# Hybrid decoder step on 8 cores: normed rows transposed by DMAs from SP in place of TensorE and ScalarE

### Which function is being tuned?

```python
def _rms(x, g):
    xf = x.astype(jnp.float32)
    y = xf * lax.rsqrt(jnp.mean(xf * xf, axis=-1, keepdims=True) + EPS)
    return (y * g.astype(jnp.float32)).astype(x.dtype)

def _layer(x, c, conv_buf, h0, pool_buf, ffn_buf, pos0, ...):
    mod = jnp.einsum('bd,de->be', jax.nn.silu(c), w_ada) + b_ada
    sh1, sc1, ga1, sh2, sc2, ga2 = jnp.split(mod[:, None, :], 6, axis=-1)
    h = _rms(x, g_pre1) * (1 + sc1) + sh1
    u = jnp.einsum('btd,de->bte', h, w_in)
    xb = u[..., :LRU_W]; gb = u[..., LRU_W:2 * LRU_W]; pb = u[..., 2 * LRU_W:]
    xc, new_conv = _causal_dwconv(xb, conv_buf, w_conv, b_conv)
    hr, h_last = _rglru(xc, h0, w_a, b_a, w_i, b_i, lam)
    lru_out = hr * jax.nn.gelu(gb)
    pz, new_pool = _multiscale_pool(pb, pool_buf, pos0)
    ...                                   # pz: grouped matmul, times pool_scale
    m = jnp.einsum('bte,ed->btd', jnp.concatenate([lru_out, pz], axis=-1), w_out)
    x = x + ga1 * _rms(m, g_post1)
    h2 = _rms(x, g_pre2) * (1 + sc2) + sh2
    up = jnp.einsum('btd,df->btf', h2, w_up)
    upc, new_ffn = _causal_dwconv(up, ffn_buf, w_fconv, b_fconv)
    f = jax.nn.gelu(upc[..., :D_FF]) * upc[..., D_FF:]
    f = jnp.einsum('btf,fd->btd', f, w_down)
    x = x + ga2 * _rms(f, g_post2)
```

### What was edited?

All 34 transposes of normed rows become transposing DMAs that SP issues (`turn1` into `hT`, `turn2` into `h2T`), between its loads and spills; TensorE's `T`, ScalarE's `evT`, the identity and the banks' waits go. VectorE evacuates modulation parts 2 and 3 later in iteration 0, their two broadcasts and part 4 move into iteration 1, and the weights of part 3 are loaded ahead of `w_out`. The sample's rows stay in `xn` between the first norm and the residual, with their own rows of G1 and SC2 in `xn` and `SC1`; the sample's W comes after U(0), and its second transpose passes through `mixT` and 8 small ScalarE copies. Part 5 has a row buffer of its own. The last Dn is done in two halves, each evacuated and stored by itself.

```diff
-def turns(k):
-
-    both = [(1, k + 1, 0), (1, k + 1, 1), (2, k - 1, 0), (2, k - 1, 1), (1, k + 1, 2), (1, k + 1, 3), (2, k - 1, 2), (2, k - 1, 3)]
-    return [(n, t, i) for n, t, i in both if has(t, i)]
-
-
-TURN = {key: n + 1 for n, key in enumerate(key for k in range(-1, NT + 1) for key in turns(k))}
+def turned(kind, k, i):
+
+    return 2 * (kind - 1) + i % 2, 16 * (2 * k + i // 2 + 1)
...
+        h2raw = at("h2raw", 7680, [128, 14 + 8 * HC + 2], BF16)
+        h2T = h2raw[:, 14:14 + 8 * HC].rearrange("p (c n) -> p c n", c=8)
...
+        g2row = at("g2row", 104000, [128, 1024])
...
+        G1s = xn[:, 1, :]
+        SC2s = SC1
...
+        def x1_rows(k, i):
+
+            return xn[:, 0, :] if k == NPT else xr[:, i % 2, :]
...
                 if q < 2:
-                    need(a_T, max(TURN[1, k, i] for i in range(nsub(k))))
-                    if k == 1:
-                        need(a_bc, 3)
+                    for i in range(nsub(k) - min(2, nsub(k)), nsub(k)):
+                        n, cnt = turned(1, k, i)
+                        need(d_t[n], cnt)
                     need(v_rw, sub(k - 2, 3) + 1)
...
-            def T(key):
-                kind, k, i = key
-                n = TURN[key]
-                need(a_id, 1)
...
-                tb = turn_bank(n)
-                slot = 2 * (kind - 1) + i % 2
-                for c in range(8):
-                    ins = pe.transpose(out=tb[:, c * 128:(c + 1) * 128], in_=hb[:, slot, c * 128:(c + 1) * 128], identity=identb[:])
-                ins.then_inc(p_T, 1)
...
+                if i == NS - 1:
+                    for half in range(2):
+                        for j in range(NJ):
+                            wd = wdA[:, j, :] if j < NWA else wdB[:, j - NWA, :]
+                            ins = pe.matmul(ps[:, r + half, :], lhsT=fT[:, j, i * 128:(i + 1) * 128], rhs=wd[:, half * 512:(half + 1) * 512],
+                                            start=(j == 0), stop=(j == NJ - 1))
+                        ins.then_inc(p_D, 1)
+                    return
...
-            for key in turns(-1):
-                T(key)
             shift_in(0)
-            for k in range(NT + 1):
-                if k < NT:
-                    Q(k, 0)
-                    Q(k, 1)
-                    if k == 0:
-                        shift_in(1)
-                    gates(k, 0)
-                    Q(k, 2)
-                    gates(k, 1)
-                    Q(k, 3)
-                    gates(k, 2)
-                    P(k, 0)
-                    P(k, 1)
-                    gates(k, 3)
-                    P(k, 2)
-                    P(k, 3)
-                    if k == 0:
-                        ada(2)
-                        bcast(2)
-                        ada(3)
-                        bcast(3)
-                    if k == 1:
-                        ada(5)
+            for k in range(NT):
+                Q(k, 0)
+                Q(k, 1)
+                if k == 0:
+                    shift_in(1)
+                gates(k, 0)
+                if k == 1:
+                    bcast(2)
+                Q(k, 2)
+                gates(k, 1)
+                if k == 1:
+                    bcast(3)
+                Q(k, 3)
+                gates(k, 2)
+                P(k, 0)
+                P(k, 1)
+                gates(k, 3)
+                if k == 1:
+                    ada(4)
+                P(k, 2)
+                P(k, 3)
+                if k == 0:
+                    ada(2)
+                if k == 1:
+                    ada(5)
                 for i in range(4):
                     if has(k - 1, i):
                         W(k - 1, i)
-                if k < NT:
-                    first = [key for key in turns(k) if key[2] < 2]
-                    rest = [key for key in turns(k) if key[2] >= 2]
-                    for key in first:
-                        T(key)
-                    for g in range(4):
-                        Z(k, g)
-                    for key in rest:
-                        T(key)
+                for g in range(4):
+                    Z(k, g)
                 if k == 0:
-                    ada(4)
+                    ada(3)
             shift_up()
-            for n in range(4):
+            U(0)
+            W(NPT, 0)
+            for n in range(1, 4):
                 U(n)
-            T((2, NPT, 0))
             for n in range(4, NU):
                 U(n)
...
-            def evT(key):
-                kind, k, i = key
-                if not has(k, i):
-                    return
-                n = TURN[key]
-                act.wait_ge(p_T, n)
-                src = turn_bank(n).rearrange("p (c t) -> p c t", c=8)
-                if kind == 1:
-                    need(p_P, 4 * k)
-                    act.copy(out=hT[:, :, i * 128:(i + 1) * 128], in_=src).then_inc(a_T, 1)
-                elif k < NPT:
-                    need(p_ada, 6)
-                    c0 = 2 + k * TM + i * 128
-                    act.copy(out=h2T[:, :, c0:c0 + 128], in_=src).then_inc(a_T, 1)
-                else:
-                    need(g_ms, 1)
-                    dst = h2T[:, :, HS:HB].rearrange("p c (s w) -> p c s w", w=10)
-                    for c in range(8):
-                        ins = act.copy(out=dst[:, c, :, 2:10], in_=src[:, c, :].rearrange("p (s w) -> p s w", w=8))
-                    ins.then_inc(a_T, 1)
+            def sample_in():
+
+                n, cnt = turned(2, NPT, 0)
+                act.wait_ge(d_t[n], cnt)
+                need(g_ms, 1)
+                dst = h2T[:, :, HS:HB].rearrange("p c (s w) -> p c s w", w=10)
+                for c in range(8):
+                    ins = act.copy(out=dst[:, c, :, 2:10], in_=mixT[:, c, 0:128].rearrange("p (s w) -> p s w", w=8))
+                ins.then_inc(a_sm, 1)
...
+            def resF_last():
+
+                i = NS - 1
+                r = d_bank(i)
+                act.wait_ge(p_D, NS)
+                need(v_F, i - 1)
+                c = ch.inc(act.activation(out=rt2[:, i % 2, 0:512], in_=ps[:, r, :], func=AF.Square, accum_out=stat(S_F, i)))
+                act.wait_ge(a_ch, c)
+                c = ch.inc(act.activation(out=stat(S_F, i + 1), in_=stat(S_F, i), func=AF.Identity, scale=1.0 / D, bias=EPS))
+                act.wait_ge(p_D, NS + 1)
+                act.wait_ge(a_ch, c)
+                c = ch.inc(act.activation(out=rt2[:, i % 2, 512:1024], in_=ps[:, r + 1, :], func=AF.Square, accum_out=stat(S_F, i)))
+                act.wait_ge(a_ch, c)
+                c = ch.inc(act.activation(out=stat(S_F, i), in_=stat(S_F, i), func=AF.Ln, scale=1.0 / D, bias=stat(S_F, i + 1)))
+                act.wait_ge(a_ch, c)
+                act.activation(out=stat(S_F, i), in_=stat(S_F, i), func=AF.Exp, scale=-0.5).then_inc(a_rF, 1)
...
                 evQ(k, 1)
                 tanh(k, 0)
+                if k == 1:
+                    spread(2, G1)
                 evQ(k, 2)
                 tanh(k, 1)
+                if k == 1:
+                    spread(3, SC2)
                 evQ(k, 3)
...
-                if k == 0:
-                    spread(2, G1)
-                    spread(3, SC2)
-                evT((1, k + 1, 0))
-                evT((1, k + 1, 1))
                 norm2(k - 1, 0)
                 norm2(k - 1, 1)
                 sqW(k - 1, 2)
                 norm1(k + 1, 2)
                 sqW(k - 1, 3)
-                evT((2, k - 1, 0))
-                evT((2, k - 1, 1))
                 for g in range(4):
                     evZ(k, g)
                 norm2(k - 1, 2)
                 norm2(k - 1, 3)
-                evT((1, k + 1, 2))
-                evT((1, k + 1, 3))
...
-                    need(d_ms[i % 2], 32)
+                    need(d_ms[i % 2], (32, 16)[i])
                     need(p_bc, 3)
-                v.scalar_tensor_tensor(out=rt[:, i % 2, :], in0=bank2(w_bank(k, i)), scalar=stat(S_W, s), in1=G1[:], op0=ALU.mult, op1=ALU.mult).then_inc(v_rw, 1)
+                v.scalar_tensor_tensor(out=rt[:, i % 2, :], in0=bank2(w_bank(k, i)), scalar=stat(S_W, s), in1=G1s if k == NPT else G1[:], op0=ALU.mult, op1=ALU.mult).then_inc(v_rw, 1)
                 v.wait_ge(v_rw, s + 1)
-                v.wait_ge(d_xr[i % 2], 16 * (2 * k + i // 2 + 1))
-                v.tensor_tensor(out=xr[:, i % 2, :], in0=rt[:, i % 2, :], in1=xr[:, i % 2, :], op=ALU.add).then_inc(v_x1, 1)
+                if k < NPT:
+                    v.wait_ge(d_xr[i % 2], 16 * (2 * k + i // 2 + 1))
...
-                if k == 0:
-                    ev_ada(2)
-                    ev_ada(3)
                 if k == 1:
+                    ev_ada(4)
                     ev_ada(5)
...
                 n2(k - 1, 0)
                 n2(k - 1, 1)
+                if k == 0:
+                    ev_ada(2)
...
                 n1(k + 1, 3)
+                if k == 0:
+                    ev_ada(3)
                 n2(k - 1, 2)
                 n2(k - 1, 3)
```

(178 more changed lines are left out.)

40 lines of the change are left out of this document (9 added, 31 removed).

### What did one profiled run look like?

The page is one execution under the profiler, slowest core; times in us unless marked ns, Lnnn a source line. Parts: engine busy times, 40 slices in busy tenths (PEclk is TensorE's granted clock), DMA queues, the critical chain, the costliest instruction groups (busy, mean ns, idle before and its releaser), DMA issues.

```text
span 938.9 us, 13391 instructions; the slowest of 8 cores (931.4 to 938.9 us)
## 1 busy us (share of the span) xinstructions
PE 756.0 (81%) x3924; PEld 362.5 (39%) x3924; DVE 563.8 (60%) x868; ACT 480.9 (51%) x894; POOL 217.1 (23%) x293
## 2 busy tenths in 40 slices
PE   0467464963973973847999999999999999999996
PEld 0143112421431432523545454544545444444442
DVE  0046143668498597675788888888888872322222
ACT  1246313747777766665566666666666651111111
POOL 1001211212131132211343434434344330000000
PEclk9969555995895995869899999999999999999998
DMA  9999745024214313068941212121221125232321
GB/s 187 177 186 169 131 59 131 1 92 138 87 46 135 117 45 114 24 160 226 166 91 25 46 23 46 23 46 26 43 38 31 32 55 195 89 135 90 125 101 67
DMA packets 24632, 87.26 MB, mean 93 GB/s; under 512 B 2128, under 2 KB 2524, under 8 KB 23792
## 3 DMA queue, kind: packets, MB, share of 16 engines
q0 software_dynamic: 10544, 35.52, 23.1%
q1 hardware_dynamic: 13644, 49.66, 15.6%
q10 hardware_dynamic: 372, 1.22, 0.4%
HBM read 102.39 MB, written 19.53 MB: 130 GB/s over the span
## 4 chain that ended last, share of the span: by engine, by line
PE 64%; DMA 13%; DVE 11%; issue 6%; ACT 4%; another core or an unknown queue 1%; DVEq 1%; POOL 0%; ACTq 0%; POOLq 0%; SPq 0%
PE ps L502 34%; PE ps L517 17%; DMA sb_stage<-w_ada 9%; PE ps L400 5%; DVE sb_pAB L925 3%; PE ps L355 2%; PE ps L468 2%; DVE sb_rt L1008 1%; DMA sb_xr<-xs 1%; DVE sb_xc L986 1%; DMA sb_xn<-xp 1%; DMA x1scr<-sb_xr 1%; PE ps L353 1%; PE ps L442 1%
## 5 line engine op out<-in xcount | busy, mean ns | idle before, releaser
L502 PE MATMUL ps<-sb_h2T,sb_wu 128*128 128x512 bf16 (+1 forms) x1760 | 336.3, 354 | 6.1 <-ACT sb_h2T L632 6.1
L502 PEld LDWEIGHTS ps<-sb_h2T,sb_wu 128*128 128x128 bf16 x1760 | 166.7, 98 | 174.9 <-issue 6.5
L748 ACT ACTIVATE sb_acc<-ps,sb_beff,sb_vecs 128x510 f32<-128x510 f32 x176 | 134.4, 778 | 78.8 <-PE ps L502 76.3
L1046 DVE SCALAR_TENSOR_TENSOR sb_acc<-ps,sb_vecs,sb_acc 128x510 f32<-128x510 f32 (+1 forms) x220 | 143.0, 667 | 48.3 <-ACT sb_acc L748 48.1
L1219 POOL TENSOR_TENSOR sb_fT<-sb_acc 128x510 bf16<-128x510 f32 (+1 forms) x110 | 122.4, 1114 | 199.0 <-ACT sb_acc L752 143.8
L1050 DVE SCALAR_TENSOR_TENSOR sb_acc<-ps,sb_vecs,sb_acc 128x510 f32<-128x510 f32 (+1 forms) x220 | 136.4, 662 | 0.0
L517 PE MATMUL ps<-sb_wdA,sb_fT 128*128 128x512 bf16 x612 | 134.9, 379 | 0.0
L1062 DVE SCALAR_TENSOR_TENSOR sb_rt<-ps,sb_stats,sb_G 128x1024 f32<-128x1024 f32 x17 | 21.8, 1283 | 117.5 <-ACT sb_stats L582 117.5
L468 PE MATMUL ps<-sb_identb,sb_hb 128*128 128x128 bf16 x272 | 34.0, 303 | 72.0 <-DVE sb_hb L1022 36.9
L517 PEld LDWEIGHTS ps<-sb_wdA,sb_fT 128*128 128x128 bf16 x612 | 59.9, 98 | 72.2
L759 ACT ACTIVATE sb_rt<-ps 128x1024 f32<-128x1024 f32 x17 | 17.4, 1024 | 129.9 <-PE ps L517 129.9
(11 more groups left out here) (124 smaller groups left out, 815.5 us busy)
## 6 DMA issues: line engine op xcount, KB each, us to landing
sb_stage<-w_ada POOLq DMA_DIRECT2D x6, 2048.0 KB, 38.4
sb_wu<-w_up POOLq DMA_DIRECT2D x22, 512.0 KB, 5.3
x1scr<-sb_xr SPq DMA_DIRECT2D x17, 512.0 KB, 2.6
sb_x1l<-x1scr SPq DMA_DIRECT2D x17, 512.0 KB, 4.0
sb_xr<-xp SPq DMA_DIRECT2D x16, 512.0 KB, 5.2
yp<-sb_x1l SPq DMA_DIRECT2D x16, 512.0 KB, 2.9
sb_xn<-xp SPq DMA_DIRECT2D x13, 512.0 KB, 4.6
sb_wdA<-w_down POOLq DMA_DIRECT2D x1, 4608.0 KB, 33.2
```

What stands on the lines that cost most here:

```text
L502: ins = pe.matmul(ps[:, 2 * (n % 4) + h, 0:N], lhsT=wu[:, j % 4, kk, h, :], rhs=h2T[:, kk, c0:c0 + N], start=(kk == 0), stop=(kk == 7))
L748: act.activation(out=u_acc(n, h), in_=u_ps(n, h, 0), func=AF.Identity, scale=v_ffn(h, j, 2), bias=bias).then_inc(a_acc, 1)
L1046: c[h] = ch.inc(v.scalar_tensor_tensor(out=a, in0=u_ps(n, h, 1), scalar=v_ffn(h, j, 1), in1=a, op0=ALU.mult, op1=ALU.add))
```

### How fast was the old version?

| | us |
|---|---|
| median of 3 runs | 939.74 (938.52 to 941.68) |
| the profiled execution's own time | 940.41 |
| span of its slowest core, in the profile | 938.9 (others from 931.4) |
| TensorE busy | 756.0 (81%) |
| VectorE busy | 563.8 (60%) |
| ScalarE busy | 480.9 (51%) |
| GpSimd busy | 217.1 (23%) |
| first part, up to the sample rows in U | 0 to 447 |
| U, then Dn | 447 to about 805, to about 931 |

### What was predicted before the run?

Up to about 447 us no engine is at its limit; TensorE waits at hand-overs. Gains 14 + 9 + 1 less 6 make 18, with some 3 us for badly hidden transposes: 15 to 22 gained, 920 us, range 898 to 942.

### Did it help?

New time over old: 1.0781, so slower.

The changed kernel takes 1012.77 us (median of 4 runs, 1009.67 to 1017.86) against 939.64 us (also of 4): ratio 1.0781, interval 1.0733 to 1.0829. It is slower by 73 us.

What follows compares the result with a forecast made beforehand.

Steps and rivals of the forecast that it cites:

- the last term of the sum: At the start: some 3 us for transposes that early weight traffic hides badly or a cold clock spoils.
- Tile 0 would be 19 us shorter: Tile 0: VectorE no longer waits 26.01 us for a late modulation part; tile 1 starts near 139, 19 us earlier.
- Two broadcasts moved into tile 1 would cost 5 us: Tile 1: two broadcasts of 2.4 us each move in, so about 14 us of the 19 stay.
- The sample tile would gain 9 us without spill and reload: Sample tile: with rows kept, the up-projection resumes near 438 in place of about 447 us, 9 us gained.
- Each of three boundaries would lose 2 us: Tile boundaries: 7 to 8 us in place of 4.8, less some 1 us of freed ScalarE time; 2 us lost each.
- The split last tile would save 1 us: Last tile, at the end of the kernel: splitting it saves 1 us.
- The strongest way to the other side: Every tile: transposing DMAs of some 10 us, boundaries lose 10 us or more, about 960 us; slower overall had chance 0.14.

### Why was the prediction wrong?

The prediction was 920 us, faster; the kernel takes 1012.8 us. The main cause is the four transposes of tile 0. They run beside the weight loads of the start, and tile 0's input products begin at 130.8 us in place of 61.6. With those four alone put back on TensorE the kernel took 957.2 us, 56 us less; the kernel before with those four alone moved to DMAs took 993.7 us, 50 us more than without.

The step that failed is the last term of the sum, "some 3 us for transposes that the early weight traffic hides badly or a cold clock spoils", which was set against a gain of 18 us. No row stood behind it: the one price that the prediction had was the landing of a plain 512 KB load, 5.2 us, a median over the whole kernel. In its place the first transpose landed after 33.4 us and the last at about 130 us, 77 us after the first was issued, and by the two runs above the term measures 50 to 56 us. With the weight loads held back all four landed 11.7 us after the first issue, so the neighbour makes them slow. The clock had little part: tile 0's first products took 9.3 us in place of 8.1.

The trace of the kernel before shows what the median hid. It issues two plain 512 KB loads in the same stretch, beside the same weights, and they landed after 30.3 and 33.3 us, although 15 of the 16 steps by which each landing is counted were in after some 12 us. No product of tile 0 needs them, so they cost nothing there. The first transpose thus landed hardly later than a plain load beside the weights; the changed kernel puts four such landings, partly one behind the other, in front of tile 0's first product. Whether four plain DMAs in their place would have cost as much was not tried.

What slowed the transposes, the trace tells in two parts.

- A transpose of 128x1024 goes as 1024 packets of 256 B, 64 for each of the 16 DMA engines if they are spread evenly, and in long stretches they alternate with the weights' packets of 2048 B: on the slowest core 432 of the one and 433 of the other started between 75 and 80 us, 404 and 405 between 90 and 95. With medians of 31 and 172 ns a transpose's turns cost about 64 x 0.203 = 13 us, an estimate from these records; with the weights held back its packets took 18 ns. Where the weights' packets take longer it is worse: between 100 and 105 us they took 1.2 us in the median, many of them of 16 KB, and only 48 packets of the transposes started.
- Some 12 us of the first transpose's 33.4 are a standstill: 123 of its packets started up to 60.3 us, the next one at 72.7, and the other 900 up to 84.8. From 60 to 70 us the traffic was 16 GB/s, where the kernel before moved 175, and the longest weight packets took 14 to 17 us on the eight cores; with tile 0's transposes on TensorE none took over 3.3 us. That both streams stood is shown; what causes it is not.

It recurs on a smaller scale: with tile 0 back on TensorE, the first two transposes of tile 1 ran beside a weight load and landed after 16.4 and 13.0 us, but TensorE did not wait for them.

SP lost time too: issues that took 1.3 us with the weights held back took up to 33 us beside them, and held the loads behind them. The page "DMA: Bandwidth & Descriptors" of the Trainium skill says in its rules for kernel authors "A transpose next to ordinary DMAs needs nothing". That concerns the data; for the time this case shows the opposite (77 us for the four beside the weights, 11.7 us without). The page "Advanced Engine Details and Errata" of the Trainium skill, section "X-Bar Transpose (TRN2)", calls transposing DMAs as fast as regular ones. In the later tiles a transpose landed in about the time of a regular DMA of twice the bytes (medians of 3.3 and 5.3 us for 256 KB into `h2T` and `hT`, 2.6 us for a spill and 4.3 us for a load of 512 KB), so per byte the trace does not agree, and in tile 0 still less.

The other steps, one by one.

- Tile 0 would be 19 us shorter, since VectorE no longer waits for a modulation part whose weights come late (part 3, counted from 0; the prediction calls it the third once and the fourth once). About right: with tile 0 back on TensorE it took 75.5 us from tile 0's products to tile 1's in place of 96.5. In the changed kernel it took 70.4 us, but there tile 0 starts 65 us later, so that figure is no test of the step.
- Two broadcasts moved into tile 1 would cost 5 us. Too small: tile 1 got 17.6 us longer. VectorE evacuates part 4 behind all pooling sums, part 5's products on TensorE wait 8.4 us for it, and the output product waits for part 5. With tile 0 on TensorE, evacuating part 4 ahead of the last two of the four groups of sums made tile 1 9.3 us shorter and the kernel 6.5 us faster.
- The sample tile would gain 9 us without spill and reload. Wrong: from tile 4's products to the sample's U it took 5.7 us more. The output product of the sample now stands behind U(0), its transpose landed only after 8.4 us, and eight copies follow. Behind it VectorE waited 19.4 us for the load of the convolution state, which landed after 25.6 us where it had taken 6.9; the stretch from there to the end is 8.7 us longer. This is read from the traces, and was not tried.
- Each of three boundaries would lose 2 us, with 7 to 8 us from the last normed rows to the next products in place of 4.8. The loss was about right, the two lengths were not: 7.6 us at tile 2 (290.8 to 298.3), but 4.8 us at tile 3 (367.3 to 372.1). The 4.8 before was read too long, since 233.05 is the end of the third of four sub-tiles; the last ended at 234.2, 3.4 us ahead of the products at 237.7, and at tile 3 it was 3.4 us as well. So these boundaries lost 4.1 and 1.3 us; tile 4's products waited for VectorE and not for a transpose.
- The split last tile would save 1 us. Right: from the last product to the end 7.1 us in place of 7.8.
- The strongest way to the other side was a transpose of 10 us in every tile, to 960 us. The direction was right and the place was wrong: behind tile 0 the medians are 3.3 and 5.3 us, in tile 0 they take up to 45 us.

Even with tile 0's transposes on TensorE and part 4 evacuated early, the kernel was 0.7% slower than before (ratio 1.0074, interval 1.0045 to 1.0103), with TensorE busy for 730.6 us in place of 756.0 and ScalarE for 453.9 in place of 480.9. So the work taken off them bought no time; it seems to have filled time in which they waited for something else. That run has the change's other parts too, so what the 30 later transposes bring by themselves was not tried.

### What carries over to other kernels?

In this case the time of a DMA made of many small packets went by what else ran on the DMA engines, not by its bytes: 3 us or 45 us for the same 256 KB. So price a DMA from the trace in the very stretch where it will run, not from a median over the kernel; here even the plain loads of that stretch took 30 us against a median of 5.2. Keep it away from bulk loads, or hold these back, where products wait for it. When a wait is removed by moving work later in program order, look at which engine's queue the moved work now stands behind.

### What did the runs show of the hardware that had not been expected?

- A transposing DMA of 128x1024 bf16 landed in 3.0 us at best and 45.4 us at worst in one run.
- Issues from SP are not always cheap: 1.2 us for a transpose at best, up to 33.0 us beside the weight stream, and 15.3 us for a plain load behind a transpose there, where two plain loads without one took 1.55 us together.
- The transposes slowed the weights as well: 16 GB/s for 10 us, and weight packets of up to 16.7 us against 3.9 us at most before.
- A plain 512 KB load beside the weight stream landed after 30.3 us in the kernel before, though 15 of the 16 steps by which the landing is counted were in after 11 us.
